# Two stick-breaking heads in one pass over the two column halves of the array

### What does this kernel compute?

```python
def stick_breaking_attention(q, k, v):        # 8 heads of 64; 1024 keys
    ...
        z = jnp.einsum('bqhd,bshd->bhqs', qt, kh).astype(f32)
        causal = spos[None, :] < tq[:, None]
        cum = jnp.cumsum(jnp.where(causal, jax.nn.log_sigmoid(-z), 0.0), axis=-1)
        log_a = jax.nn.log_sigmoid(z) + cum[..., -1:] - cum
        a = jnp.where(causal, jnp.exp(log_a), 0.0).astype(v.dtype)
        return jnp.einsum('bhqs,bshd->bqhd', a, vh)     # the product that is changed
```

### What does the change do?

The product of a head is no longer made on its own, every second turn. Every fourth turn (11, 15, 19, 23) the two heads of a pair are multiplied together: block by block, head 2m into PSUM partitions 0 to 63 and head 2m + 1 into 64 to 127, alternating. The two `spT` buffers hold the two heads of the pair. The output of a pair is copied to `osT` in one copy of 128 partitions. The semaphores `out` and `kept` now count pairs, and the waits on them are changed to match; the last product stays in turn 23 and the last copy in turn 24.

```diff
--- before.py
+++ after.py
@@ -1439,8 +1439,8 @@
                 UN.wait(pe, u - 1, "sum")
             else:
                 CV.wait(pe, 0, "out")
-            if N0 + u + 3 >= 10:
-                SB.wait(pe, min((N0 + u + 3 - 10) // 2, SU - 1), "kept")
+            if u >= 3:
+                SB.wait(pe, min((u - 3) // 4, SU // 2 - 1), "kept")
             for j in range(n):
                 last = nc.tensor.matmul(unit_out, pT[u % 2][:, j], vals[:, first + j, ND * g:ND * g + ND],
                                         start=(j == 0), stop=(j == n - 1))
@@ -1468,17 +1468,18 @@
                 last = nc.tensor.transpose(pair(2)[:, j * P:(j + 1) * P], sbz[s % 4][:, j * P:(j + 1) * P], ident[:])
             SB.done("turned", last)
 
-        def pe_sb_out(pe, s):
-            m, r = sb_rows(s)
-            SB.wait(pe, s, "copied")
-            if s >= 1:
-                SB.wait(pe, s - 1, "kept")
-            before = 2 * s + 8 - N0 - 3
-            if before >= 0:
-                UN.wait(pe, min(before, UALL - 1), "sum")
+        def pe_sb_out(pe, m):
+
+            for a in range(2):
+                SB.wait(pe, 2 * m + a, "copied")
+            if m >= 1:
+                SB.wait(pe, m - 1, "kept")
+            UN.wait(pe, 4 * m + 1, "sum")
             for j in range(TB):
-                last = nc.tensor.matmul(PS[r, 7, 0:P], sv_tok[:, m, j, r], spT[s % 2][:, j],
-                                        start=(j == 0), stop=(j == TB - 1))
+                for a in range(2):
+                    r = slice(SD * a, SD * a + SD)
+                    last = nc.tensor.matmul(PS[r, 7, 0:P], sv_tok[:, m, j, r], spT[a][:, j],
+                                            start=(j == 0), stop=(j == TB - 1))
             SB.done("out", last)
 
         def pe_attn(pe):
@@ -1499,8 +1500,8 @@
                     pe_gate(pe, h)
                 if during(u - 3, UALL):
                     pe_out(pe, u - 3)
-                if odd and during(s - 4, SU):
-                    pe_sb_out(pe, s - 4)
+                if odd and during(s - 4, SU) and s % 2:
+                    pe_sb_out(pe, (s - 5) // 2)
                 if odd and during(s - 3, SU):
                     pe_sb_turn(pe, s - 3)
 
@@ -1573,9 +1574,9 @@
             UN.done("weight", nc.vector.tensor_tensor(wrow[:, c:c + 1], wrow[:, c:c + 1], gate, ALU.mult))
             UN.wait(dve, u, "out")
 
-            s, odd = divmod(N0 + u + 3 - 9, 2)
-            if not odd and during(s, SU):
-                SB.wait(dve, s, "out")
+            m_out, after = divmod(u - 2, 4)
+            if after == 0 and during(m_out, SU // 2):
+                SB.wait(dve, m_out, "out")
             UN.wait(dve, u, "weight")
             if u >= NH:
                 UN.wait(dve, u - NH, "sum")
@@ -1591,11 +1592,10 @@
                 s, odd = divmod(h, 2)
                 if during(h - N0 - 4, UALL):
                     dve_sum(dve, h - N0 - 4)
-                if not odd and during(s - 5, SU):
-                    v = s - 5
-                    m, r = sb_rows(v)
+                if not odd and during(s - 6, SU) and s % 2 == 0:
+                    v = (s - 6) // 2
                     SB.wait(dve, v, "out")
-                    SB.done("kept", nc.vector.tensor_copy(osT[r, m], PS[r, 7, 0:P]))
+                    SB.done("kept", nc.vector.tensor_copy(osT[:, v], PS[:, 7, 0:P]))
                 u = h - N0
                 if during(u, UALL):
                     g, m, head, kind, first, n, keys, vals, mask = unit(u)
@@ -1631,7 +1631,7 @@
                     v = s - 3
                     SB.wait(dve, v, "turned")
                     if v >= 2:
-                        SB.wait(dve, v - 2, "out")
+                        SB.wait(dve, v // 2 - 1, "out")
                     SB.done("copied", nc.vector.tensor_copy(spT[v % 2][:].rearrange("p k n -> p (k n)"), pair(2)))
```

### What did one profiled run look like?

One profiled execution on the slowest core, in us unless ns is written; L12 is line 12 of the kernel. 1 busy time (PEld: TensorE's weight loads), 2 busy tenths in 40 slices (PEclk: granted clock), 3 DMA queues, 4 the chain that ended last, 5 costly groups with the idle time before them and its releaser, 6 DMA issues.

```text
span 782.3 us, 9792 instructions; the slowest of 8 cores (771.5 to 782.3 us)
## 1 busy us (share of the span) xinstructions
PE 690.2 (88%) x4055; PEld 529.8 (68%) x4055; DVE 438.2 (56%) x599; ACT 283.2 (36%) x365; POOL 95.0 (12%) x56
## 2 busy tenths in 40 slices
PE   2859999999786999999969679799899986699996
PEld 1736888887675787887858445466476775488885
DVE  2433155366896523252413177876865358789984
ACT  3432115234111212112121323456432294677772
POOL 0011323232111113121110000010400000000000
PEclk9969999999898999999979789899999998799999
DMA  9492011010123121121040593522114089599990
GB/s 254 160 284 106 27 54 58 28 54 28 59 62 81 59 64 55 55 79 58 4 186 18 171 344 107 215 81 78 58 54 161 2 275 340 216 295 338 342 341 27
DMA packets 31068, 103.28 MB, mean 132 GB/s; under 512 B 12416, under 2 KB 13104, under 8 KB 24880
## 3 DMA queue, kind: packets, MB, share of 16 engines
q1 hardware_dynamic: 31024, 102.65, 39.7%
HBM read 94.65 MB, written 8.00 MB: 131 GB/s over the span
## 4 chain that ended last, share of the span: by engine, by line
PE 76%; DVE 13%; DMA 6%; ACT 2%; issue 2%; SPq 0%; PEldq 0%; DVEq 0%; PEld 0%; ACTq 0%
PE PS L683 15%; PE PS L1701 13%; PE PS L244 13%; PE PS L1146 6%; PE PS L779 5%; PE PS L1445 3%; PE PS L1423 3%; PE PS L452 2%; PE PS L1480 2%; PE PS L784 2%; DMA own_raw<-in_w_own 2%; PE PS L1431 2%; DMA staged<-staging 1%; PE PS L379 1%; PE PS L810 1%
## 5 line engine op out<-in xcount | busy, mean ns | idle before, releaser
L1687 DVE TENSOR_TENSOR late_lo<-ring,late_hi 128x2048 fp32r<-128x2048 f32 x41 | 93.5, 2289 | 10.8 <-ACT late_hi L1683 10.7
L683 PE MATMUL PS<-hT_hi,w_hi 128*128 128x512 f32 (+1 forms) x224 | 89.9, 401 | 0.0
L683 PE MATMUL PS<-hT_hi,w_lo 128*128 128x512 f32 (+1 forms) x224 | 89.7, 400 | 0.0
L683 PE MATMUL PS<-hT_lo,w_hi 128*128 128x512 f32 (+1 forms) x224 | 89.6, 400 | 0.0
L1683 ACT ACTIVATE late_hi<-ring 128x2048 fp32r<-128x2048 f32 x41 | 78.3, 1915 | 17.7 <-PE PS L1701 15.9
L229 POOL CAST w_hi<-w_raw 128x1024 fp32r<-128x1024 f32 x23 | 24.2, 1054 | 322.8 <-PE PS L683 182.0
L231 POOL TENSOR_TENSOR w_lo<-w_raw,w_hi 128x1024 fp32r<-128x1024 f32 x23 | 59.3, 2579 | 1.8
L1146 PE MATMUL PS<-gate_raw,h_own 128*128 128x512 f32 x96 | 49.1, 639 | 0.8 <-ACT gates L1162 0.8
L683 PEld LDWEIGHTS PS<-hT_hi,w_hi 128*128 128x128 f32 x224 | 43.1, 193 | 7.8
L683 PEld LDWEIGHTS PS<-hT_hi,w_lo 128*128 128x128 f32 x224 | 42.9, 192 | 7.9
L683 PEld LDWEIGHTS PS<-hT_lo,w_hi 128*128 128x128 f32 x224 | 42.8, 191 | 7.8
(11 more groups left out here) (316 smaller groups left out, 1334.7 us busy)
## 6 DMA issues: line engine op xcount, KB each, us to landing
ring<-in_w_own SPq DMA_DIRECT2D x42, 1024.0 KB, 9.6
gate_raw<-in_w_own SPq DMA_DIRECT2D x24, 512.0 KB, 7.5
w_raw<-in_w_ctx SPq DMA_DIRECT2D x23, 512.0 KB, 3.4
own_raw<-in_w_own SPq DMA_DIRECT2D x4, 2048.0 KB, 14.0
staged<-staging SPq DMA_DIRECT2D x12, 512.0 KB, 4.6
xin<-in_x SPq DMA_DIRECT2D x8, 512.0 KB, 6.1
svraw<-staged SPq DMA_DIRECT2D x1, 2048.0 KB, 10.2
skT<-staged SPq DMA_DIRECT2D x2, 1024.0 KB, 8.0
```

The lines of the kernel that those rows point to most:

```text
L683: last = nc.tensor.matmul(PS[:, 6 + half, s.start - 512 * half:512], w[b][:, k, :], r[:, k, s], start=(n == 0), stop=(n == PER_JOB - 1))
L1687: nc.vector.tensor_tensor(late_lo[i % NSPLIT][:], ring[i % NRAW][:], late_hi[i % NSPLIT][:].bitcast(F32), ALU.subtract).then_inc(late_low, 1)
```

### How fast was the old version?

| what | value |
|---|---|
| time, median of 3 runs | 793.02 us (792.44 to 793.06) |
| span of the profiled execution, slowest core | 782.3 us |
| spans of the eight cores | 771.5 to 782.3 us |
| PE busy | 690.2 us (88%) |
| DVE busy | 438.2 us (56%) |
| ACT busy | 283.2 us (36%) |
| chain that ended last | PE 76%, DVE 13%, DMA 6% |

### Faster or slower?

Change in run time: -1.1%.

The changed kernel takes 785.12 us (median of 4 runs, 782.83 to 786.19), the kernel before 793.04 us in the same comparison: ratio 0.9893, 95% interval 0.9872 to 0.9914, that is 7.9 us less.

What follows compares the result with a forecast made beforehand. The prediction took TensorE to bound the attention turns: four pairs save 6.1 to 7.6 us, perhaps 1 us more at the low clock and 1 us back for new waits, giving 786.4 us, range 784.2 to 791.0 us.

Steps and rivals of the forecast that it cites:

- main step: In the attention turns, two heads' products on different column halves run side by side; four pairs save 6.1 to 7.6 us.
- The serial cost: Heads' product: a pair of heads takes 3.78 us without overlap, or 3.8 us in one piece if tiles sharing rows run serially.
- strongest way to the other side: Heads' product: tiles sharing rows run one after the other, a pair takes 3.8 us, time about 794.8 us; no separate chance.
- The argument from the compress products: Compress products: 63 columns took 30 ns each, against some 58 ns expected from 118 ns for 128, so two ran together.
- "1 us more" at the low clock: Heads' product: if the pair that meets the low clock halves its cost as well, 1 us more is saved.
- "1 us back" for new waits: Attention turns: new waits on VectorE, whose scan and copies stand closer to TensorE's turn, may take back 1 us.

### Why was the prediction right?

The prediction of 786.4 us, 784.2 to 791.0 us, held: the time is 785.1 us. Its main step held; four smaller ones did not, and they moved little.

**The main cause of the 7.9 us is that two products on different column halves run at the same time.** A pair of heads, 32 matmul instructions, takes 1.90 us in the changed kernel; a single head, 16 instructions, took 1.89 us. With the same turns, waits and copies, but the even head's eight blocks ahead of the odd head's, a pair takes 3.26 us, and the kernel gains only 0.2% over the kernel before (ratio 0.998, interval 0.9962 to 0.9997), where the change gains 1.1% (0.9893, 0.9872 to 0.9914). With four blocks of each head in turn a pair takes 2.50 us. The Trainium skill, "TensorE: Matmul & The Clock Gate", Part 3, says that several small products placed on different tiles of the array run at the same time, and its table has column packing at 2.38 times with three tiles. Here, with 128 rows and two halves of 64 columns, the trace agrees that they do, at the full factor of two.

**The engine set the pace, so the saving arrived.** The forecast said that the attention turns are bound by TensorE and that its saved time passes to the end. The heads' product fell from 16.86 to 9.33 us of the chain, 7.5 us. The stretch from the first to the last product of the sparse attention shrank from 116.4 us to 107.6 to 109.0 us, and at equal clock the slowest core's span fell from 782.3 to 774.3 us. On one chip, among cores with a mean granted clock of 0.94 or more, the slowest span fell by 7.2 us. The end of the phase kept its shape, as forecast: the last unit waits 0.73 us for VectorE's copy, and waited 0.85 us.

**The serial cost was mis-sized.** The forecast's 3.78 us is right for two heads in separate turns (2 x 1.89 us), but its strongest way to the other side also took 3.8 us for two heads in one row. One instruction is recorded with 273 ns, and in the trace the next starts about 109 ns behind it. A second head right behind the first would so add 16 x 0.109 = 1.74 us, 3.6 us in all. Even head by head a pair took 3.26 us, as at the passage from one half to the other some instructions overlap (0.35 us). Alternating, an instruction pair took 1.90 us / 16 = 119 ns, the lower end of the forecast's 118 to 140 ns: pairs follow each other at the pace of single ones.

**The argument from the compress products was weaker than it looked.** The forecast took the time of an instruction as proportional to its columns, so that 30 ns for 63 columns meant two at a time. In the same trace the units' products (L1445), which stream 64 columns, take about as long per instruction, 1.73 / 16 = 108 ns, as the heads' (L1480) with 128:

```profile
598.24 1.73 PE PS L1445 x16
599.97 1.89 PE PS L1480 x16
```

So the compress products did run several at a time, but their rows don't say how many, and their tiles differ in rows too. That two column halves give the full factor of two was a likely guess that came true.

**"1 us more" at the low clock was wrong.** The pair that meets the low clock costs 3.61 us, as the one head before it did. Its partner ran elsewhere at 1.89 us, so this pair saves 1.89 us like the others. What the clock did give is that on 8 of 16 cores in two executions of the changed kernel the slow stretch behind the stop near 557 us was shorter: the unit's product there took 1.30 us, as against 2.37 us on the other eight and on every core before. That makes the difference between 107.6 and about 108.8 us. The cause of it was not tried.

**"1 us back" for new waits named the wrong engine.** No new wait for VectorE came. But on all 16 cores TensorE now waits 0.55 to 0.71 us for ScalarE, in the first turn that lost its product: the transposes of a head need PSUM banks that ScalarE is still copying from, and a product of 1.89 us used to cover that. Small savings balance it on the profiled cores: 0.16 us on the heads' transposes, 0.15 us each on the stop near 560 us and on one unit's product, 0.12 us on the wait at the end. The Trainium skill, "TensorEngine Tiling (Array Packing)", Key Properties, says that a change of tiling mode drains the engine. The rows bear that out only in part: a head's eight transposes, which use all 128 columns, take 1.02 us behind a head's product of 64 columns, and in three later turns without one 0.88, 0.88 and 1.00 us. No run here isolates it.

**Why the two profiles hid the gain.** Their spans are 782.3 us before and 783.3 us after, while the times differ by 7.9 us. The execution profiled before ran its last stage at a granted clock of 1.00 (700 to 740 us), the one after at 0.81, and its merge and MLP products took 147 to 151 us instead of 140 to 141 us. The kernel before, profiled again, took 146.5 to 147.5 us for them at 0.87 to 0.90 on six cores; the changed kernel took 147.4 to 147.8 us on its four cores at 0.88 to 0.91, and 141.0 to 141.6 us on six cores of another execution at full clock. At equal clock the stage is thus about 0.9 us longer than before, and the rest of what differs between the executions is the clock that they get. Whether the change has a hand in how often a die gets 0.81 was not tried.

### What carries over to other kernels?

When two products use only 64 output rows each, send them to the two halves of PSUM's partitions and alternate them block by block: here, with 128 rows and f32, the second one was free. The order in the queue matters as much as the placement, as one half after the other gave back 1.36 of the 1.9 us of a pair at full clock. Before taking a piece of work out of a turn, look at what it covered: here 0.55 us of a wait came to light behind it. Before comparing two spans, compare the granted clock stage by stage, and take the difference in the stage that was changed.

### What was not expected of the hardware?

- Instructions of the other half overlapped only near a passage from one half to the other in the queue. One passage hides 0.35 us, three hide 1.1 us (3.61 - 2.50), fifteen hide all of the second head.
- Weight loads didn't hold this back, although each is recorded with 137 ns and both halves use the same 128 rows: in 0.3 us of the changed kernel 8 loads and 10 matmuls were in work, against 4 and 5 of a single head.
- Work taken away can cost clock. With the odd heads cut to one block, in the turns of the kernel before, 7.6 us of matmuls left the chain, but the kernel gained 3.5 us. The engine had stopped for 2.8 us near 560 us, as in every kernel here, and its granted clock then fell to 0.50 of 2.4 GHz, that is 1.2 GHz. Before the change it was back at 1.00 from 571 us on. With the cut heads it stayed at 0.50 from 564 to 571 us, though the engine was busy all the time, and was 0.67 on average from 571 to 578 us.
